# RMS norms deferred to the eviction in a two-block transformer kernel

**Profile.** How to read it: one execution, slowest core, us unless ns; L and a number is a source line. 1 busy time by engine, 2 the same in 40 slices (tenths; PEclk the granted TensorE clock), 3 DMA queues, 4 the chain that set the end, 5 groups by cost and what they waited for, 6 DMA issues and landing times.

```text
span 3061.3 us, 35543 instructions
## 1 busy us (share of the span) xinstructions
PE 2891.4 (94%) x13610; PEld 2353.4 (77%) x13610; DVE 1468.3 (48%) x2341; ACT 996.5 (33%) x1463; POOL 1399.4 (46%) x553
## 2 busy tenths in 40 slices
PE   7988899998989999888989999999999999999997
PEld 5745787876876678667878888888888888888886
DVE  3376421222145523447968779550003555555554
ACT  3255321222134532333233333332223222222222
POOL 5691454544320023433346777774445444444441
PEclk9979999998987999999999999999999999999999
DMA  3200222323210012322234556556455666666652
GB/s 126 69 0 30 80 92 88 108 74 148 83 56 1 1 55 82 110 83 69 90 124 149 167 158 195 186 158 196 146 200 169 192 193 193 194 193 194 193 193 70
DMA packets 222318, 375.89 MB, mean 123 GB/s; under 512 B 11152, under 2 KB 142608, under 8 KB 211216
## 3 DMA queue, kind: packets, MB, share of 16 engines
q1 hardware_dynamic: 222224, 374.68, 37.4%
HBM read 305.43 MB, written 69.21 MB: 122 GB/s over the span
## 4 chain that ended last, share of the span: by engine, by line
PE 78%; DVE 7%; issue 7%; POOL 5%; ACT 3%; DMA 0%; POOLq 0%; SPq 0%; DVEq 0%; ACTq 0%
PE bank L255 15%; PE bank L256 15%; PE bank L257 15%; PE bank L1835 8%; PE bank L1836 8%; PE bank L1837 8%; POOL rows_b L1651 4%; DVE cacc L434 2%; PE bank L1167 2%; PE bank L1138 2%; PE bank L1815 1%; PE bank L1147 1%; POOL u_lo L1615 1%; DVE xl L398 1%; PE bank L1757 0%
## 5 line engine op out<-in xcount | busy, mean ns | idle before, releaser
L247 POOL TENSOR_TENSOR w_lo<-w_raw,w_hi 128x2048 fp32r<-128x2048 f32 (+2 forms) x96 | 419.1, 4366 | 757.2 <-ACT w_hi L242 757.0
L1632 POOL TENSOR_TENSOR v_lo<-v_raw,v_hi 128x1024 fp32r<-128x1024 f32 x128 | 308.5, 2410 | 376.9 <-ACT v_hi L1628 376.9
L1615 POOL TENSOR_TENSOR u_lo<-u_raw,u_hi 128x1024 fp32r<-128x1024 f32 x128 | 324.6, 2537 | 340.1 <-ACT u_hi L1609 340.1
L2002 DVE TENSOR_TENSOR h_lo<-h_raw,h_hi 128x512 fp32r<-128x512 f32 x128 | 309.9, 2421 | 351.2 <-ACT h_hi L1637 351.1
L255 PE MATMUL bank<-xh,w_lo 128*128 128x512 f32 x1056 | 422.6, 400 | 34.8 <-DVE xl L398 17.8
L256 PE MATMUL bank<-xl,w_hi 128*128 128x512 f32 x1056 | 417.9, 396 | 0.0
L257 PE MATMUL bank<-xh,w_hi 128*128 128x512 f32 x1056 | 417.4, 395 | 0.0
L255 PE MATMUL bank<-xh,u_lo 128*128 128x512 f32 x1024 | 405.0, 395 | 0.3 <-POOL u_lo L1615 0.3
L1835 PE MATMUL bank<-h_hi,v_lo 128*128 128x512 f32 x1024 | 399.5, 390 | 4.2 <-DVE h_lo L2002 4.2
L256 PE MATMUL bank<-xl,u_hi 128*128 128x512 f32 x1024 | 399.5, 390 | 0.0
L257 PE MATMUL bank<-xh,u_hi 128*128 128x512 f32 x1024 | 399.4, 390 | 0.0
(11 more groups left out here) (339 smaller groups left out, 4471.6 us busy)
## 6 DMA issues: line engine op xcount, KB each, us to landing
w_raw<-w_small SPq DMA_DIRECT2D x80, 1024.0 KB, 4.9
u_raw<-expert_u SPq DMA_DIRECT2D x128, 512.0 KB, 3.7
v_raw<-expert_v SPq DMA_DIRECT2D x128, 512.0 KB, 5.1
h_scratch<-h_act SPq DMA_DIRECT2D x128, 256.0 KB, 2.1
g_scratch<-stage SPq DMA_DIRECT2D x8, 4096.0 KB, 16.8
h_raw<-h_scratch SPq DMA_DIRECT2D x128, 256.0 KB, 2.7
g_in<-g_scratch SPq DMA_DIRECT2D x64, 512.0 KB, 4.1
w_raw<-w_small SPq DMA_DIRECT2D x8, 768.0 KB, 4.3
```

What stands on the lines that cost most here:

```text
L247: pool.tensor_tensor(wl[g % 2][:, :n], raw[g % 2][:, :n], wh[g % 2][:, :n].bitcast(F32), ALU.subtract).then_inc(sem("lo_done"), 1)
L1615: pool.tensor_tensor(u_lo[c % 2][:, :, :], u_raw[c % 4][:, :, :], u_hi[c % 2][:, :, :].bitcast(F32), ALU.subtract)\
L1632: pool.tensor_tensor(v_lo[c % 4][:, :], v_raw[c % 4][:, :], v_hi[c % 4][:, :].bitcast(F32), ALU.subtract)\
L2002: dve.tensor_tensor(h_lo[c % 4][:, :], h_raw[c % 4][:, :], h_hi[c % 4][:, :].bitcast(F32), ALU.subtract)\
```

**Timings so far.**

- median of 3 runs: 3056.68 us (3056.48 to 3058.37)
- span of the profiled execution: 3061.3 us
- TensorE matmul (PE) busy: 2891.4 us, 94%
- VectorE (DVE) busy: 1468.3 us, 48%
- GpSimd (POOL) busy: 1399.4 us, 46%
- ScalarE (ACT) busy: 996.5 us, 33%
- chain that ended last: PE 78%, DVE 7%, issue 7%, POOL 5%, ACT 3%

**Task.**

```python
def rms_norm(x, g):
    xf = x.astype(jnp.float32)
    y = xf * lax.rsqrt(jnp.mean(xf * xf, axis=-1, keepdims=True) + EPS)
    return (y * g.astype(jnp.float32)).astype(x.dtype)
...
h = rms_norm(x, norm1_g[layer]);  proj = h @ w_in[layer]
...
h = rms_norm(x, norm2_g[layer])
gate, val = jnp.split(h @ w_up[layer], 2, axis=-1)
gate = jax.nn.silu(causal_depthwise_conv(gate, ffn_dw_w[layer], ffn_dw_b[layer]))
x = x + (gate * val) @ w_down[layer]
...
u = rms_norm_2(h, norm_mix[l]);   ... u @ w_in[l] ...
h = h + memory_cross_attention(rms_norm_2(h, norm_cross[l]), rms_norm_2(mem, norm_mem[l]), ...)
h = h + peer_ffn(rms_norm_2(h, norm_ffn[l]), peer_wq[l], peer_subkeys[l], peer_u[l], peer_v[l])
```

**Patch.** The layers behind n1 to n5 and nm now take the unnormalised tile times the gain, split into halves one tile at a time as the residual tile is finished (`gained_hi` on ScalarE, `gained_lo` on VectorE). The sum of squares and the spreading of 1/std are issued behind the first and second output tile of the layer (`behind=`), 1/std is copied to a row in SBUF, and each eviction multiplies by it. Evictions that ScalarE made straight from PSUM (sigmoid of the gates) now follow a VectorE multiply into SBUF. The down layers wait for each lower half by itself. For n5 the normalised tiles are made again in the shadow of `peer_q`, since the experts need them. The first loads come in the order parameters, weight block, x. Halves that would be overwritten too early got buffers of their own.

```diff
@@ linear_pe
+                        if first_step and n < len(behind):
+                            behind[n](pe)
@@
+        def gained_hi(act, st, src, hi, gain, n, k):
+            norm_inc(act.activation(hi[:, k, :n], src[:, k, :n], ACT.Copy, scale=col(gain, k)), st, "hi")
+        def square(act, st, src, sq, n, k):
+            norm_inc(act.activation(sq[:, k, :n], src[:, k, :n], ACT.Square), st, "sq")
@@ splits_gained (was splits_and_squares)
                 for k in range(b * t["tiles"], (b + 1) * t["tiles"]):
                     act.wait_ge(sem("bank_free"), 4 + t["tile"] + k + 1)
-                    act.activation(nrm2[:, k, :], resid[:, k, :], ACT.Square).then_inc(sem("norm_sq"), 1)
...
+                    gained_hi(act, st, resid, hi, gain, S, k)
+                    square(act, st, resid, nrm2, S, k)
+            split_hi(act, t["block"] + t["nb"] + 1)
@@
+        def gained_lo(dve, st, src, hi, lo, gain, n, k):
+            norm_wait(dve, st, "hi", KD, k + 1)
+            norm_inc(dve.scalar_tensor_tensor(out=lo[:, k, :n], in0=src[:, k, :n], scalar=col(gain, k),
+                                              in1=hi[:, k, :n].bitcast(F32), op0=ALU.mult, op1=ALU.subtract), st, "lo")
+        def norm_row(dve, st, row, n):
+            norm_wait(dve, st, "rstd", 1, 1)
+            norm_inc(dve.tensor_copy(row[:, :n], NORM_BANKS[st][1][:, :n]), st, "spread")
+            norm_wait(dve, st, "spread", 1, 1)
-            dve.wait_ge(sem("norm_rstd"), before(st, 1) + 1)
-            for k in range(KD + 1):
-                if k < KD:
-                    dve.scalar_tensor_tensor(out=sq[:, k, :n], in0=src[:, k, :n], scalar=col(gain, k),
-                                             in1=att_bank[1][:, :n], op0=ALU.mult, op1=ALU.mult).then_inc(sem("norm_h"), 1)
-                if k % 2:
-                    norm_low(dve, st, sq, hi, lo, n, k - 1)
@@ block1_act
+            split_hi(act, 0)
+            act.wait_ge(sem("params_loaded"), 16)
             for half in range(2):
                 act.wait_ge(sem(f"x_loaded{half}"), 16)
-                squares(act, resid, nrm1, S, half * KD // 2, (half + 1) * KD // 2)
+                for k in range(half * KD // 2, (half + 1) * KD // 2):
+                    gained_hi(act, "n1", resid, xh, "norm1", S, k)
+            split_hi(act, 1)
+            for k in range(KD):
+                square(act, "n1", resid, nrm1, S, k)
             act.wait_ge(sem("consts"), N_CONST)
-            split_hi(act, 0)
-            norm_act(act, "n1", nrm1, norm_stat1, xh, S)
-            split_hi(act, 1)
+            norm_std(act, "n1", norm_stat1, S)
@@ block1_pe
-            wait(pe, ("consts", N_CONST))
-            norm_pe(pe, "n1", nrm1, norm_diag1, S)
-            linear_pe(pe, "in_fm", weights_first("in_fm", xh, xl), S, follow_norm(pe, "n1"))
+            def first_sum(pe):
+                wait(pe, ("consts", N_CONST))
+                norm_sum("n1", nrm1, S)(pe)
+
+            linear_pe(pe, "in_fm", weights_first("in_fm", xh, xl), S, follow_lo(pe, "n1"),
+                      behind=(first_sum, norm_spread("n1", norm_diag1, S)))
...
-            linear_pe(pe, "out1", weights_first("out1", xh, xl), S, follow(pe, "mix1_lo"))
-            norm_pe(pe, "n2", nrm2, norm_diag2, S)
-            done = 0
+            linear_pe(pe, "out1", weights_first("out1", mix_h, mix_l), S, follow(pe, "mix1_lo"))
             for half in range(2):
                 linear_pe(pe, f"up{half}", weights_first(f"up{half}", xh, xl), S,
-                          None if half else follow_norm(pe, "n2"))
-                done += FHALF[half]
-                pe.wait_ge(sem("ff_lo"), done)
-                linear_pe(pe, f"down{half}", weights_first(f"down{half}", fh, fl), S)
...
+                          None if half else follow_lo(pe, "n2"),
+                          behind=() if half else (norm_sum("n2", nrm2, S), norm_spread("n2", norm_diag2, S)))
+                linear_pe(pe, f"down{half}", weights_first(f"down{half}", fh, fl), S, follow(pe, "ff_lo", half * FHALF[0]))
@@ add_to_resid
                 dve.tensor_tensor(resid[:, n, :], bank[:, :], resid[:, n, :], ALU.add).then_inc(sem("bank_free"), 1)
+                if norm and n >= 1:
+                    gained_lo(dve, norm, resid, hi, lo, gain, S, n - 1)
                 if norm and n >= 2:
                     add_squares(dve, norm, nrm2, S, n - 1)
@@ block1_dve, in_fm: q and k, then the gated half of the convolution
-                dve.tensor_copy(qk[:, n, :], bank[:, :]).then_inc(sem("bank_free"), 1)
+                dve.tensor_tensor(qk[:, n, :], bank[:, :], rstd_row[:, :], ALU.mult).then_inc(sem("bank_free"), 1)
...
+                dve.tensor_tensor(cpad[:, j, TAPS - 1:], bank[:, :], rstd_row[:, :], ALU.mult).then_inc(sem("bank_free"), 1)
...
+                dve.tensor_tensor(glu_sig[j % 2][:, :], bank[:, :], rstd_row[:, :], ALU.mult).then_inc(sem("bank_free"), 1)
+                if j >= 1:
+                    gated(j - 1)
@@ block1_dve, up
+                    bank = tile_ready(dve, f"up{half}", 2 * b)
+                    gate = f_gate[j % 2]
+                    dve.tensor_tensor(gate[:, :], bank[:, :], rstd_row[:, :], ALU.mult).then_inc(sem("bank_free"), 1)
...
                     value = tile_ready(dve, f"up{half}", 2 * b + 1)
+                    dve.tensor_tensor(f_out[j % 2][:, :], value[:, :], rstd_row[:, :], ALU.mult).then_inc(sem("bank_free"), 1)
...
-                    dve.tensor_tensor(f_out[j % 2][:, :], value[:, :], f_silu[j % 2][:, :], ALU.mult)\
-                       .then_inc(sem("bank_free"), 2)
+                    dve.tensor_tensor(f_out[j % 2][:, :], f_out[j % 2][:, :], f_silu[j % 2][:, :], ALU.mult)\
+                       .then_inc(sem("ff_out"), 1)
@@ make_consts
+            split_lo(pool, 0)
@@ block2_pe
+            linear_pe(pe, "cross_q", weights_first("cross_q", xh, xl), S, follow_lo(pe, "n4"), behind=(two_sums, two_spreads))
+            linear_pe(pe, "cross_k", weights_first("cross_k", mem_h, mem_l, MEM), MEM, follow_lo(pe, "nm"))
@@ block12_loads
-            norm_done(sp, "n3")
+            norm_wait(sp, "n3", "sum", 1, 1)
...
-            sp.wait_ge(sem("br_lo"), KD)
+            sp.wait_ge(sem("lin_done"), LAYER["branch"]["tile"] + 16)
@@ block3: scores scaled per 128 tokens, normalised tiles made again
+                for tt in range(QT):
+                    ins = act.activation(s_all[:, n * S + tt * NK:n * S + (tt + 1) * NK], att_bank[n % 4][:, tt * NK:(tt + 1) * NK],
+                                         ACT.Copy, scale=norm_stat2[:, QT + tt:QT + tt + 1])
...
-            norm_dve(dve, chain, "n5", resid, nrm2, norm_stat2, norm_diag2, xh, xl, "norm_ffn", S)
+            norm_rstd(dve, chain, "n5", norm_stat2, norm_diag2, rstd_row, S)
+            for k in range(KD):
+                dve.scalar_tensor_tensor(out=nrm2[:, k, :], in0=resid[:, k, :], scalar=col("norm_ffn", k), in1=rstd_row[:, :],
+                                         op0=ALU.mult, op1=ALU.mult).then_inc(sem("u_nrm"), 1)
@@ block.sync
+            sp.dma_start(params[:, :], io["params"]).then_inc(sem("params_loaded"), 16)
+            load_blocks(sp, 0, 1)
             for half in range(2):
                 ks_ = slice(half * KD // 2, (half + 1) * KD // 2)
                 sp.dma_start(resid[:, ks_, :], io["x_t"][:, ks_, :]).then_inc(sem(f"x_loaded{half}"), 16)
-            load_blocks(sp, 0, 1)
-            sp.dma_start(params[:, :], io["params"]).then_inc(sem("params_loaded"), 16)
```

More of the change, by code:

```diff
@@ L184, in build_program @@
         wgt = [at(f"wgt{i}", [P, NW], STK + (25 + 5 * i) * KB) for i in range(2)]
+        mix_h = [at(f"mix_h{k}", [P, S], SCR + (2 * k if k < CT else 24 + 2 * (k - CT)) * KB, F32R) for k in range(KD)]
+        mix_l = [at(f"mix_l{k}", [P, S], SCR + (8 + 2 * k if k < CT else 16 + 2 * (k - CT)) * KB, F32R) for k in range(KD)]
         qk_sq = at("qk_sq", [P, 8, S], STK)
@@ L200, in build_program @@
         f_out = [at(f"f_out{i}", [P, S], SCR + (56 + 2 * i) * KB) for i in range(2)]
+        f_gate = [at(f"f_gate{i}", [P, S], SCR + (60 + 2 * i) * KB) for i in range(2)]
         class Chain:
@@ L258, in products, with linear_pe @@
             return last
-        def linear_pe(pe, name, pairs_of, ncols, ready=None, between=None):
+        def linear_pe(pe, name, pairs_of, ncols, ready=None, between=None, behind=()):
             t = LAYER[name]
@@ L266, in step @@
             def step(i):
+                first_step = isinstance(i, int) and i == 0
                 for s in range(u):
@@ L295, in w, with x @@
                     return x[slot][:, k * cols + m * P:k * cols + m * P + P]
-                return [(w(wh, k), w(wl, k), hi[:, k, :n], lo[:, k, :n]) for k in range(kt)]
+                def x(part, k):
+                    return part[k][:, :n] if isinstance(part, list) else part[:, k, :n]
+                return [(w(wh, k), w(wl, k), x(hi, k), x(lo, k)) for k in range(kt)]
             return pairs
```

(171 more changed lines are left out.)

154 lines of the change are left out of this document (87 added, 67 removed).

**Predicted.** TensorE, busy 94% of the span, was taken to bound the kernel, so gains come only where it idles or runs slowly. 54.5 (norms) + 9 (start) + 8 (down layers) - 3.7 (VectorE), about 68 us, gave 2989 us, range 2977 to 3009.

**After the run.** The kernel now needs 1.8% less time.

The changed kernel takes 3003.47 us (median of 4 runs, 2999.07 to 3004.37) against 3057.52 us for the kernel before (also 4 runs), 54 us less: ratio 0.982, 95% interval 0.9806 to 0.9834. The time forecast was 2989 us in a range of 2977 to 3009 us; it came out 14 us above the point.

The account below looks back on a forecast made before the run.

Parts of the forecast that it names:

- The norm term: At the five norm windows: TensorE's idle time and low-clock running, together 54.5 us, nearly all taken as removed.
- its 8 us: Down layers: 6.2 us of waits for the lower halves go, with some 2 us of low clock behind them.
- the start: Kernel start: first product at about 12.5 us instead of 25.7, less 2 us for constants and 2 for moved matmuls: 9 us.
- 3.7 us for extra VectorE work: Up layers, gate path before the convolution, top-16 search: added passes and multiplies cost 3 to 4 us, 3.7 in the sum.
- The slower outcome that was named: 22 up blocks: weight splits or lower halves late by 3.5 us each, 77 us lost, about 3066 us; chance of slower 0.02.

**Why the time fell, and why by less than forecast.**

**Main cause: the statistics of each norm left TensorE's path.** Before, TensorE stood idle for 7.0 to 8.6 us at each norm while squares were summed, 1/std made and spread, tiles multiplied and split, and then began the next layer at the low clock. After, those five stages are 54.5 us shorter in the trace (485.5 to 431.0 us). With the sum and the spread alone put back ahead of each layer's first product, the upper and lower halves of each tile still made early, the kernel took 3036.0 us, 32.5 us of the gain gone. Some 10 us of these are a delay that the statistics meet only there, told below.

**The norm term** of the forecast was 54.5 us, by busy time times granted clock, and the stages gave 54.5 us. That the total fits so well is partly luck: n5's stage gave 12.7 us where 11.2 were counted, n2's 10.4 where 11.2 and n3's 9.5 where 10.4 were. What the forecast did not see is how the two parts of the change share it. Making the halves of each tile early is worth little where the statistics stay in front (0.9 to 2.6 us in three stages). There the diagonal of 1/std, a VectorE pass, began while GpSimd split a weight block, took 3.2 us in place of 0.69 at n2, and kept TensorE waiting 3.8 us in place of 1.3; so it gave back some 2.5 us of each norm's gain, about 10 us at four norms.

**The clock.** The forecast counted the low clock inside each norm's window, and that was right. The same 13610 matmuls are 25.7 us less busy. With only the down layers changed, 6.2 us of waiting removed shortened the two down stages by 11.0 us: 4.8 us of low clock went with the waits where the forecast counted 2, so its 8 us was too small. By the granted clock the level is full (2.4 GHz) or half of it (1.2 GHz), and the half-speed stretches of the two stages came around each wait. That is what the Trainium skill, "TensorE: Matmul & The Clock Gate", Part 1, says: an idle TensorE falls to 1.2 GHz and a busy one runs at 2.4. The traces agree.

**The step that failed is the start.** The forecast was a gain of 9 us, from a first product at 12.5 us and 2 us of waiting for constants. The first product did come at 13.7 us in place of 25.7, but the first layer ended at 115.3 us against 115.7: 0.35 us gained, with TensorE idle for 22.1 us up to there where it was 22.4 before. The sum of squares sits behind tile 0 in TensorE's fixed order, and TensorE waited 8.4 us there for VectorE, which had first to make eight lower halves and then add seven squares. With sum and spread issued behind tiles 2 and 3 instead, the layer ended at 107.6 us and the kernel took 2995.0 us, 8.5 us less. One cause of the lateness was measured too: one addition took 4.87 us where its neighbours take 0.69, while GpSimd split a weight block from 22.45 to 27.27 us. With that split held back until the additions were done the long pass was gone, the wait fell to 3.5 us and the layer ended 2.8 us earlier.

**A loss that was not forecast: `cross_o`, 22.2 to 26.4 us.** The forecast allowed 3.7 us for extra VectorE work and placed it in the up layers, the convolution's gate and the top-16 search. In the search TensorE waited for nothing new, and in the up layers only 1.8 us for a weight split; the first attention stage, behind the gate, grew by 0.8 us. The larger loss sat in a layer with four short tiles to a weight block: ScalarE split the next weights before it made the first upper half, and VectorE waited 7.4 us for it; the lower half then met GpSimd's pass and took 4.56 us in place of 0.74. The eviction that frees TensorE's bank stood behind it in VectorE's queue: 2.4 us of idle time, and low clock after it. With ScalarE's two steps exchanged the layer took 22.0 us. That took away both the wait and the meeting; by the trace the meeting made the gap, since a lower half of 0.74 us would have let the eviction start 3.8 us earlier, ahead of the gap, but no run shows one without the other.

**The sum.** Forecast 68 us: 54.5 + 9 + 8 - 3.7. In the traces: 54.5 + 0.35 + 11.3, less 4.2 for `cross_o` and about 4 spread over the other stages (the first attention 0.8, its output layer 0.8, the gates 1.0), 58 us; the remaining 6 us of the 64 in the traces come from an attention stage that the change does not touch and whose length differs by as much between traces of the same code (186.7 to 192.7 us). Timed, it is 54 us, with an interval of 51 to 59. The start alone is 8.65 of the 14 us that the forecast was too fast. The slower outcome that was named, late splits in the up layers, did not come: the `up1` stage took 108.8 us in both kernels.

**What to carry to other kernels.**

A scale that commutes with a product can be applied when its output is evicted, and its statistics can then be issued behind the first output tiles; but on an engine with a fixed order, ask at which tile they will be ready, and put them there (behind tile 0 TensorE waited 8.4 us for them here, behind tile 2 not at all). Price a wait by its idle time and by the low clock after it, here 11.0 us for 6.2 in the two down stages. And when work moves to VectorE with its operands in SBUF, look at what GpSimd does at that moment and at what stands behind the pass in VectorE's queue.

**What the runs showed of the hardware.**

In these traces a VectorE pass with two SBUF operands does not end before a weight split of GpSimd (a subtraction over SBUF) that it began under. Of the 48 lower halves of the changed kernel, the eight that began under a weight split took 4.59 us at the median, the other 40 took 0.74. The addition of squares that began at 22.95 us, beside a split from 22.45 to 27.27 us, ended at 27.82 us, 0.55 us after it. VectorE's `tensor_tensor` evictions that read PSUM took 0.69 us at the median under a split as without it. The Trainium skill, "SBUF — State Buffer", section "SBUF: two separate sides", says that the two engines hold a shared port pair by an exclusive lock for a whole instruction; the traces agree, and holding the split back confirmed it at one place. It also reached the up layers, where the convolution's first pass now reads SBUF and not PSUM, and there with a single SBUF tensor and a column of scalars: 20 of its 22 passes began under a split, and the median is 2.70 us, against 0.81 us from PSUM before. Together with the added passes VectorE is busy 97 us more, and no TensorE wait in the up layers names it.

How many matmuls run at the low clock differs between runs of the same code: the second block's attention took 186.7 to 192.7 us in seven traces, with the low-clock stretches placed differently.
